# A hybrid decoder block on 8 cores: 26 leading products of ones, block 0 in halves, a new order of steps, one step handed from VectorE to ScalarE, h turned in three parts

## Chip, cores and metric

One Trainium2 chip, 8 cores, one program on all of them with no exchange between cores. The metric is the device time of the slowest core in microseconds (us), as the median of several executions. Each core computes the 128 rows of the output that are its own; the rows ahead of them are processed again on each core as far as the recurrences need them.

## The reference, cut to what matters

```python
n = rms_norm(x, norm_mix); z = n @ w_in            # q, k, v, g, u, q_m, gates
ret = retention(rope(q), rope(k), v)               # state over the earlier blocks of 128 rows
ret = ret * rsqrt(mean(ret**2)) * silu(g)
ssm = s5(u, ...)                                    # complex scan per group, Re(C x) + D u, gelu, GLU
mattn = softmax(q_m @ k_m.T / 8) @ v_m              # 256 rows of memory
merged = sig(g_R)*(ret@w_R) + sig(g_S)*(ssm@w_S) + sig(g_M)*(mattn@w_M)
h = x + merged @ w_out
# PEER: 8 heads, product keys 128x128, the best 16 experts of each head
q = rms_norm(h) @ w_q; s = q . keys; idx, w = top16(s)
h += sum(gelu(rms_norm(h) . u_exp[idx]) * w * v_exp[idx])
y = rms_norm(h)
```

x is 1024 x 1024 f32; w_in has 5632 columns; there are 16384 experts with a row of u and a row of v each.

## The kernel before

The rows are in 8 blocks of 128. Blocks 0 to 6 are the earlier ones of a core, block 7 (`OWN`) is its own. Matrices come as units of 1024 x 512. A product of f32 values is made of three bf16 products (`three`, L928 to L930): upper x upper, upper x lower, lower x upper part. The upper part of a weight is a bf16 copy by ScalarE, scaled by the norm's gain (step `split`, L754), its lower part the rest, by VectorE (L1288), one row group of 128 rows (a 256 KB load) at a time. For blocks of x the step `x` of VectorE (L1278) makes the lower part. Later weights (gates, q, g, br, out) are loaded in four pieces of 512 KB each, and the step `low` (L1292) makes the lower part of one piece.

**Order.** Each engine runs a list of steps written by hand: `PE_STEPS` (TensorE), `DVE_STEPS` (VectorE), `ACT_STEPS` (ScalarE), `POOL_STEPS` (GpSimd) and `SP_STEPS` (SyncE, which only issues loads). An engine waits in its own list on semaphores of the others. PSUM has two rings of banks: `main` (4 banks) and `misc` (3 banks); a step on TensorE takes the next bank once the step that had it before is read out. `MAIN_READER` and `MISC_READER` name who reads.

**Steps that matter here.** `pair k`, `pair v`, `pair u` are TensorE's first steps: blocks 0 and 1 against k, v and u together, row group by row group. `state b` adds block b's outer product to the retention state (L1025). `k b`, `v b`, `u b` are the projections of block b, 24 products each (N = 512, u: N = 256 for the earlier blocks). `s5 0` to `s5 4` on VectorE and ScalarE make the S5 tables; `bturn` and `lturn` turn them. `mv`, `mk`: the memory's values and keys, with `memrow` for its norms. `gm` and `carry` give the S5 state at the start of the own block, `uturn` turns the own block's u and memory query, and its reader makes the masked u (`um`), D u (`skip`) and `memory_q`. `bu` and `scan` are the own block's S5 scan. `br dh i` are the branch products, `gturn` turns the merged sum, `out` the output projection, `hturn` turns h, `wq` and `score2` make the queries and scores of PEER, and `sel` picks the experts.

**The rest.** For each of the 128 places, GpSimd issues an indirect load of 128 rows of 8 KB (1 MB, L702) into one of 12 buffers; VectorE makes the dot product (L1666), ScalarE the gelu and a diagonal matrix, TensorE adds the weighted v rows (L971). The first loads start when `sel 0` has written the first index.

## Time and profile before

| what | value |
|---|---|
| runs | 652.63, 653.03, 675.81 us; median 653.03 |
| profiled execution | 649.77 us, span of its slowest core 647.9 us |
| spans of all cores | 645.1 to 647.9 us |
| PE busy | 502.4 us (78%) |
| DVE busy | 456.2 us (70%) |
| ACT, POOL busy | 164.4 us, 168.4 us |
| HBM read | 190.95 MB, 296 GB/s over the span |

PE is TensorE, DVE VectorE, ACT ScalarE, POOL GpSimd, SP SyncE. Between the span and the execution's own time lie 1.9 us of start and end. Busy shares are means over stages with different limits, so the stages are read one by one.

### The profile page before, as it was taken

What the parts mean: (1) busy time and instruction counts of PE and PEld (TensorE: products, weight loads), DVE (VectorE), ACT (ScalarE), POOL (GpSimd) and SP (SyncE); (2) the same over time, 40 slices, a digit from 0 to 9 for tenths busy, and PEclk for the clock granted to TensorE, in tenths of its full rate; (3) what the DMA queues carried; (4) which work ended last, traced back from release to release, by engine and by line L of the source; (5) the groups of instructions that cost most, each with busy time, mean ns of one, the idle gap of its engine ahead of it and who ended that gap; (6) DMA issues with size and microseconds to landing.
All of it is one profiled execution on the core that took longest, in us unless ns stands there. A gap on an engine that the chain in (4) does not pass through costs nothing.

```text
span 647.9 us, 6554 instructions; the slowest of 8 cores (645.1 to 647.9 us)
## 1 busy us (share of the span) xinstructions
PE 502.4 (78%) x2035; PEld 256.3 (40%) x2054; DVE 456.2 (70%) x1221; ACT 164.4 (25%) x381; POOL 168.4 (26%) x179
## 2 busy tenths in 40 slices
PE   4999999999999988859838837738648639468874
PEld 1474586464455388624313313313213214123331
DVE  4959989799997965397684684594594595395444
ACT  4775842001142012322021021120120121121112
POOL 0025100001610023234414415225226224323300
PEclk9999999999999999988969869879889888977799
DMA  8995388355997959999999999999999999999993
GB/s 258 322 321 190 118 256 275 103 183 183 312 337 263 304 188 321 340 322 344 338 344 343 327 341 329 344 340 343 337 333 335 340 343 333 336 343 335 344 342 136
DMA packets 34595, 191.92 MB, mean 296 GB/s; under 512 B 3968, under 2 KB 4224, under 8 KB 17280
## 3 DMA queue, kind: packets, MB, share of 16 engines
q0 software_dynamic: 18432, 134.23, 60.9%
q1 hardware_dynamic: 15696, 56.66, 27.0%
q10 hardware_dynamic: 432, 0.61, 0.3%
q8 instruction: 17, 0.28, 0.2%
q14 instruction: 18, 0.15, 0.1%
HBM read 190.95 MB, written 0.52 MB: 296 GB/s over the span
## 4 chain that ended last, share of the span: by engine, by line
PE 37%; DVE 23%; DMA 23%; issue 11%; ACT 3%; POOL 1%; SPq 0%; POOLq 0%; DVEq 0%; ACTq 0%
DMA rows<-in_experts,idx 21%; PE main L971 9%; PE main L930 7%; PE main L928 7%; PE main L929 7%; PE main L1172 4%; DVE junk L1666 3%; DVE match L1652 1%; POOL rows L702 1%; DVE match L1653 1%; DVE chosen L1654 1%; DMA x_turned<-in_x_turned 1%; DVE wf L1292 1%; DVE ws L1485 1%; PE misc L1188 1%
## 5 line engine op out<-in xcount | busy, mean ns | idle before, releaser
L971 PE MATMUL main<-rows,diag 128*128 128x512 f32 x508 | 252.3, 657 | 119.0 <-ACT diag L729 119.0
L1666 DVE CUSTOM_DVE_ANT_0 junk<-rows,x_expert 128x1024 f32<-128x1024 f32 x128 | 153.9, 1224 | 118.4 <-DMA rows<-in_experts,idx 117.9
L971 PEld LDWEIGHTS main<-rows,diag 128*128 128x128 f32 x508 | 105.1, 212 | 266.3 <-ACT diag L729 140.4
L702 POOL DMA_INDIRECT rows<-in_experts,idx x128 | 134.9, 1054 | 251.4 <-PE main L971 190.8
L928 PE MATMUL main<-w,x_turned 128*128 128x512 bf16 (+1 forms) x187 | 66.4, 355 | 11.1 <-DVE w L1288 8.2
L930 PE MATMUL main<-w,x_turned 128*128 128x512 bf16 (+1 forms) x190 | 67.3, 354 | 0.2
L929 PE MATMUL main<-w,x_turned 128*128 128x512 bf16 (+1 forms) x188 | 66.7, 355 | 0.3
L902 ACT ACTIVATE gel<-hid 128x4 f32<-128x4 f32 (+2 forms) x37 | 7.6, 205 | 231.1 <-DVE hid L1666 231.1
L1292 DVE TENSOR_TENSOR wf<-wf 128x1024 bf16<-128x1024 f32 x44 | 56.7, 1358 | 0.3
L729 ACT ACTIVATE diag<-con,fac 128x128 f32<-128x128 f32 x127 | 41.0, 390 | 8.3 <-DVE fac L1246 8.3
L646 POOL TENSOR_SCALAR stat<-stat 128x1 f32<-128x1 f32 (+2 forms) x11 | 6.1, 558 | 116.4 <-ACT x_rows L748 53.6
L928 PEld LDWEIGHTS main<-w,x_turned 128*128 128x128 bf16 x192 | 19.0, 99 | 28.9 <-issue 9.9
L679 POOL TENSOR_TENSOR scan_tmp<-ws,etab 128x512 f32<-128x512 f32 x1 | 6.1, 6109 | 78.2 <-DVE ws L1485 78.2
L1172 PE MATMUL main<-h_t,wf 128*128 128x128 f32 x224 | 26.2, 275 | 0.0
L930 PEld LDWEIGHTS main<-w,x_turned 128*128 128x128 bf16 x192 | 19.1, 100 | 17.6 <-issue 1.7
L897 ACT ACT_TABLE_LOAD x8 | 10.3, 1283 | 61.6 <-DVE sel L1650 61.6
L1172 PEld LDWEIGHTS main<-h_t,wf 128*128 128x128 f32 x224 | 25.6, 192 | 0.0
L929 PEld LDWEIGHTS main<-w,x_turned 128*128 128x128 bf16 x192 | 19.0, 99 | 16.5 <-issue 1.1
L930 PE MATMUL main<-wf,own_hl 128*128 128x512 bf16 x56 | 21.7, 387 | 0.1
L1246 DVE TENSOR_TENSOR fac<-gel,wt 128x4 f32<-128x4 f32 (+2 forms) x37 | 6.0, 162 | 22.4 <-ACT gel L902 22.4
L929 PE MATMUL main<-wf,own_hl 128*128 128x512 bf16 x54 | 20.9, 387 | 0.4 <-issue 0.3
L928 PE MATMUL main<-wf,own_hl 128*128 128x512 bf16 x53 | 20.5, 387 | 0.0
(369 smaller groups left out, 602.9 us busy)
## 6 DMA issues: line engine op xcount, KB each, us to landing
wf<-in_weights SPq DMA_DIRECT2D x44, 512.0 KB, 8.1
wf<-in_weights SPq DMA_DIRECT2D x4, 2048.0 KB, 10.6
stage<-in_weights SPq DMA_DIRECT2D x20, 256.0 KB, 9.2
x_turned<-in_x_turned SPq DMA_DIRECT2D x8, 512.0 KB, 7.9
x_rows<-in_x_rows SPq DMA_DIRECT2D x8, 512.0 KB, 9.9
more_stage<-in_weights SPq DMA_DIRECT2D x12, 256.0 KB, 9.0
apart<-in_weights SPq DMA_DIRECT2D x4, 512.0 KB, 6.9
rows<-in_experts,idx POOLq DMA_INDIRECT x128, 21.8
```

What stands on the lines that cost most here:

```text
L702: pool.indirect_dma_start(buf[n % NBUF][:, :], None, ins["experts"], bass.IndirectOffsetOnAxis(idx[:, n:n + 1], 0)).then_inc(got[n % NBUF] ...
L729: act.activation(diag[:, n % 8, :], col("ident"), ACT.Copy, scale=fac[:, n:n + 1]).then_inc(diag_ready, 1)
L897: act.activation(wt[:, PK * hd:PK * hd + PK], fin[:, :], ACT.Exp, bias=sel1[:, hd, 0:1], scale=one(H_RS), accum_out=sel1[:, hd, 1:2]).then ...
L902: act.activation(gel[:, first:first + count], hid[:, first:first + count], ACT.Gelu_apprx_tanh).then_inc(gelued, 1)
L928: pe.matmul(ps, a(0), b(0), start=first, stop=False)
L929: pe.matmul(ps, a(0), b(1), start=False, stop=False)
L930: return pe.matmul(ps, a(1), b(0), start=False, stop=last)
L971: mm = pe.matmul(sum_ps[j][:, :], diag[:, n % 8, :], buf[n % NBUF][:, D + j * HALF:D + (j + 1) * HALF], start=False, stop=n == LAST - 1)
L1172: mm = pe.matmul(tile(ps, i), wq[hd // 2][:, kd, at:at + P], h_t[:, kd, :], start=kd == 0 and i == 0, stop=kd == KD - 1, skip_group_check= ...
L1188: mm = pe.matmul(tile(ps, i), q_t[s[1] % 2][:, i, :], keys[:, 2 * s[1] + i, :], start=True, stop=True)
L1292: tt(halves[:, :, :, 0], as_f32(s[1], s[2]), halves[:, :, :, 1], ALU.subtract).then_inc(low_ready, 1)
L1666: dve.tensor_tensor_reduce(junk[:, n % 2, :], buf[n % NBUF][:, 0:D], xe[:, :], 1.0, 0.0, ALU.mult, ALU.add, hid[:, n:n + 1]).then_inc(dott ...
```

## The change

- **Warming.** GpSimd sets a tile `warm` (128 x 512 bf16) to 1. TensorE multiplies it by itself 26 times (N = 512) into `state_ps` ahead of its first wait; nobody reads the result.
- **Block 0 in halves.** Its load becomes two of 256 KB (`first 0`, `first 1`), each with its own lower part on VectorE. Block 1's load comes after row groups 0 to 2 of k instead of ahead of row group 1. In `pair k`, TensorE takes row groups 0 to 2 for block 0 alone, then the same for block 1, then groups 3 to 7 for both.
- **Order.** The x values of blocks 3 and 4 are split ahead of the S5 tables' steps or of the memory's; `bturn` comes after `k 3`; `state 2` and `state 3` go between the memory's steps, `state 4` and the `lturn` steps between projections. On VectorE `s5 2`, `own`, `gate` pieces and others move, among them all four `low` of gate 3 from between `k 5` and `k 6` to behind `gm 1`.
- **uturn.** Read by ScalarE with seven ACTIVATEs in place of five VectorE instructions.
- **Branch stage.** One `low` of br 1 and one of out 0 go ahead of `br 0 2`, out of the places between the branch sums.
- **h.** `out 1` is added to h in two quarters, and `hturn` becomes three steps of 4, 2 and 2 tiles; `wq 0` follows in three parts.

```diff
+H_TILES = (range(0, 4), range(4, 6), range(6, 8))
 PE_STEPS = [
-    ("pair", "k"), ("pair", "v"), ("pair", "u"), ("state", 0), ("v", 2), ("state", 1), ("u", 2), ("k", 2), ("bturn",), ("k", 3),
-    ("v", 3), ("memrow",), ("v", 4), ("k", 4), ("mv",), ("mk",), ("state", 2), ("state", 3), ("u", 3), ("u", 4), ("lturn", 0), ("lturn", 1), ("state", 4),
-    ("lturn", 2), ("lturn", 3), ("v", 5), ("u", 5), ("v", 6), ("u", 6), ("k", 5), ("u", 7), ("k", 6), ("state", 5), ("gm", 0), ("gm", 1),
+    ("pair", "k"), ("pair", "v"), ("pair", "u"), ("state", 0), ("v", 2), ("state", 1), ("u", 2), ("k", 2), ("k", 3), ("bturn",),
+    ("v", 3), ("v", 4), ("memrow",), ("state", 2), ("k", 4), ("mv",), ("state", 3), ("mk",), ("u", 3), ("u", 4), ("v", 5), ("state", 4), ("u", 5),
+    ("lturn", 0), ("lturn", 1), ("v", 6), ("lturn", 2), ("lturn", 3), ("u", 6), ("k", 5), ("u", 7), ("k", 6), ("state", 5), ("gm", 0), ("gm", 1),
...
 DVE_STEPS = [
-    ("x", 0), *split("k", 0, 1), ("x", 1), *split("k", 1, 8), ("rope", 0), *split("v", 0, 5), ("k", 0), *split("v", 5, 8), ("k", 1),
-    *split("uq", 0, 8), ("x", 2), ("rope", 1), ("s5", 0), ("s5", 1), ("x", 3), ("memlo",), ("memdiag",), ("k", 2), ("x", 4),
-    *split("mem", 0, 3), ("s5", 2), ("k", 3), *split("mem", 3, 5), ("own",), *split("mem", 5, 8), ("bturn",), ("memrow",), ("s5", 3),
-    ("x", 5), ("own_low",), ("s5", 4), ("k", 4), ("mk",), *low(("gate", 0), 0, 4), ("mtab", 0), ("mtab", 1), ("x", 6), ("mtab", 2),
-    *low(("gate", 1), 0, 4), ("x", 7), ("cs", 7), *low(("gate", 2), 0, 4), ("k", 5), *low(("gate", 3), 0, 4), ("k", 6), ("uturn",),
-    ("gm", 0), ("gm", 1), *low("q", 0, 2), ("k", 7), ("gm", 2), ("gm", 3), ("gm", 4), *low("q", 2, 4), ("gm", 5), ("gm", 6), ("gm", 7),
+    ("first", 0), *split("k", 0, 1), ("first", 1), *split("k", 1, 3), ("x", 1), *split("k", 3, 8), ("rope", 0), *split("v", 0, 5), ("k", 0), *split("v", 5, 8), ("k", 1),
+    *split("uq", 0, 8), ("x", 2), ("rope", 1), ("s5", 0), ("x", 3), ("s5", 1), ("k", 2), ("x", 4), ("memlo",), ("memdiag",),
+    *split("mem", 0, 3), ("k", 3), *split("mem", 3, 8), ("bturn",), ("memrow",), ("s5", 2), ("k", 4), ("x", 5), ("own",), ("mk",), ("s5", 3),
+    ("own_low",), ("s5", 4), ("x", 6), *low(("gate", 0), 0, 4), ("mtab", 0), ("mtab", 1), ("mtab", 2),
+    ("x", 7), *low(("gate", 1), 0, 4), ("cs", 7), ("k", 5), *low(("gate", 2), 0, 4), ("k", 6), ("gm", 0), ("gm", 1), *low(("gate", 3), 0, 4), *low("q", 0, 2), ("k", 7), ("gm", 2), ("gm", 3), ("gm", 4), *low("q", 2, 4), ("gm", 5), ("gm", 6), ("gm", 7),
...
-    ("retained",), *low(("br", 0), 1, 3), ("rturn",), ("y",), *low(("br", 0), 3, 4), *low(("br", 1), 0, 3), ("glu",), ("br", 0, 2), *low(("br", 1), 3, 4),
-    ("br", 0, 1), *low(("out", 0), 0, 1), ("br", 0, 0), *low(("out", 0), 1, 2), ("br", 1, 2), ("gturn", 0), ("br", 1, 1), *low(("out", 1), 0, 1), ("br", 1, 0),
+    ("retained",), *low(("br", 0), 1, 3), ("rturn",), ("y",), *low(("br", 0), 3, 4), *low(("br", 1), 0, 4), ("glu",), *low(("out", 0), 0, 1), ("br", 0, 2),
+    ("br", 0, 1), ("br", 0, 0), *low(("out", 0), 1, 2), ("br", 1, 2), ("gturn", 0), ("br", 1, 1), *low(("out", 1), 0, 1), ("br", 1, 0),
...
 SP_STEPS = [
-    ("tokens", 0), *split("k", 0, 1), ("tokens", 1), *split("k", 1, 8), *split("v", 0, 8),
+    ("first", 0), *split("k", 0, 1), ("first", 1), *split("k", 1, 3), ("tokens", 1), *split("k", 3, 8), *split("v", 0, 8),
...
+        pool.memset(warm[:, :, :], 1.0)
         pool.memset(ones[:, :], 1.0)
...
+        pe.wait_ge(half_set, 1)
+        for _ in range(WARMING):
+            pe.matmul(state_ps[:, :], warm[:, 0, :], warm[:, :, :].rearrange("p a b -> p (a b)"), start=True, stop=True)
         pe.wait_ge(con_in, 16)
...
-                for kd in range(KD):
+                order = [(kd, b) for kd in range(KD) for b in range(2)]
+                if s[1] == "k":
+                    order = [(kd, b) for b in range(2) for kd in range(3)] + order[6:]
...
+            elif k == "uturn":
+                by_pe(act, s)
+                src = bank(s)
+                for ct in range(2):
+                    for half in range(2):
+                        act.activation(um[:, ct, half, :], src[:, ct * P:(ct + 1) * P], ACT.Copy, scale=col("group", half))
+                act.activation(memory_q[:, :, :], src[:, SW:2 * SW].rearrange("p (a t) -> p a t", a=2), ACT.Copy)
+                for ct in range(2):
+                    i = act.activation(skip[:, ct, :], src[:, ct * P:(ct + 1) * P], ACT.Copy, scale=col("d", ct))
...
             elif k == "out":
                 by_pe(dve, s)
-                cols = slice(s[1] * HALF, (s[1] + 1) * HALF)
-                out_done(s, tt(h[:, cols], bank(s), h[:, cols], ALU.add))
+                if s[1]:
+                    tt(h[:, HALF:HALF + SW], bank(s)[:, 0:SW], h[:, HALF:HALF + SW], ALU.add).then_inc(h_quarter, 1)
+                    out_done(s, tt(h[:, HALF + SW:], bank(s)[:, SW:], h[:, HALF + SW:], ALU.add))
```

ScalarE's list moves `v 4` and `mv` ahead of parts of the S5 tables in the same way.

## Rows read from the trace of the kernel before

**Rows 1.** Busy time by stage: PE, PEld, DVE, ACT, POOL, PEclk, DMA share, GB/s.
```profile
40.00:50.00 10.00, 9.89 (x62) 6.28 (x63) 2.75 (x22) 9.91 (x21) 1.12 (x4) 1.00 0.98 327
...
100.00:120.00 20.00, 19.89 (x116) 11.36 (x117) 19.21 (x21) 3.24 (x10) 0.00 (x0) 1.00 0.71 230
...
400.00:500.00 100.00, 64.05 (x130) 26.45 (x128) 63.60 (x211) 17.98 (x48) 34.26 (x33) 0.86 0.99 338
```

**Rows 2.** Timeline of the start: start us, us, what, idle before it and its releaser.
```profile
0.73 0.20 POOL L649 MEMSET ones<- 128x128 f32 x1 [0.29 <-POOLq L1774]
...
8.20 0.58 PE L928 MATMUL main<-w,x_turned 128*128 128x512 bf16 x1 [8.20 <-DVE w L1288]
...
9.54 1.31 DVE L1278 TENSOR_TENSOR x_turned<-x_turned 128x1024 bf16<-128x1024 f32 x1 [1.45 <-DMA x_turned<-in_x_turned]
10.14 1.38 ACT L754 ACTIVATE w<-stage,con 128x512 bf16<-128x512 f32 x2 [2.83 <-DMA stage<-in_weights]
...
10.91 0.61 PE L928 MATMUL main<-w,x_turned 128*128 128x512 bf16 x1 [1.28 <-DVE x_turned L1278]
...
16.43 0.47 PE L929 MATMUL main<-w,x_turned 128*128 128x512 bf16 x1
...
16.95 0.38 PE L928 MATMUL main<-w,x_turned 128*128 128x512 bf16 x1
...
17.17 0.38 PE L929 MATMUL main<-w,x_turned 128*128 128x512 bf16 x1
```

**Rows 3.** Timelines of PE and DVE from 36 to 57 us, then PE's waits to 270.
```profile
39.03 1.06 PE L1025 MATMUL state_ps<-v,kdec 128*128 128x128 f32 x8
...
54.40 0.63 PE L952 MATMUL misc<-con,bbar 128*128 128x128 f32 x4 [0.44 <-DVE near L1229]
56.07 0.39 PE L928 MATMUL main<-w,x_turned 128*128 128x512 bf16 x1 [1.05 <-DVE x_turned L1278]
```
```profile
48.76 0.17 DVE L1326 TENSOR_TENSOR small<-small 128x8 f32<-128x8 f32 x1 [5.90 <-ACT small L770]
```
```profile
PE main L928 <- issue: 0.4, 1, 0.4
```

**Rows 4.** DMA issues in 38.9 to 39.5 us: KB each, median us to landing.
```profile
x_turned<-in_x_turned SPq DMA_DIRECT2D x2, 512.0 KB, 7.6
```

**Rows 5.** Timeline of DVE from 110 to 153 us.
```profile
121.38 5.06 DVE L1292 TENSOR_TENSOR wf<-wf 128x1024 bf16<-128x1024 f32 x4
129.73 1.29 DVE L1413 TENSOR_TENSOR rot<-main,rope 128x512 f32<-128x512 f32 x2 [3.30 <-PE main L930]
...
132.13 0.76 DVE L1438 TENSOR_TENSOR um<-misc,con 128x256 f32<-128x256 f32 x2 [0.31 <-PE misc L952]
...
133.65 0.26 DVE L1455 CUSTOM_DVE_ANT_0 gm_junk<-misc,mtab 128x112 bf16<-128x112 f32 x1
...
152.72 0.69 DVE L1472 TENSOR_TENSOR prod_of<-misc,etab 128x512 f32<-128x512 f32 x1 [0.17 <-PE misc L1059]
```

**Rows 6.** Timeline of ACT: v of block 7, and a copy of 128x128 out of PSUM.
```profile
144.92 0.69 ACT L721 ACTIVATE v<-main,stat 128x512 f32<-128x512 f32 x1 [14.45 <-PE main L930]
...
232.02 0.28 ACT L881 ACTIVATE q_t<-main 128x128 f32<-128x128 f32 x1 [2.51 <-PE main L1163]
```

**Rows 7.** Timelines of DVE and PE from 203 to 230 us.
```profile
203.54 0.42 DVE L1549 SCALAR_TENSOR_TENSOR ssm<-ssm,misc 128x256 f32<-128x256 f32 x1 [1.44 <-ACT ssm L871]
...
205.76 0.69 DVE L1561 SCALAR_TENSOR_TENSOR merged<-sg,main 128x512 f32<-128x512 f32 x1 [1.01 <-PE main L930]
```
```profile
211.91 0.66 PE L952 MATMUL misc<-con,merged 128*128 128x128 f32 x4 [0.76 <-DVE merged L1566]
218.50 0.66 PE L952 MATMUL misc<-con,merged 128*128 128x128 f32 x4 [0.51 <-DVE merged L1566]
...
228.38 0.66 PE L952 MATMUL misc<-con,x_rows 128*128 128x128 f32 x4 [0.35 <-DVE x_rows L1579]
```

**Rows 8.** Timeline of POOL: the first indirect load.
```profile
235.02 1.22 POOL L702 DMA_INDIRECT rows<-in_experts,idx  x1 [4.62 <-DVE idx L1606]
```

More of the change, by code:

```diff
@@ L208 @@
                "br": "dve", "out": "dve", "wq": "act"}
-MISC_READER = {"bturn": "dve", "lturn": "act", "memrow": "dve", "uturn": "dve", "gm": "dve", "qkturn": "act",
+MISC_READER = {"bturn": "dve", "lturn": "act", "memrow": "dve", "uturn": "act", "gm": "dve", "qkturn": "act",
                "score": "dve", "mix": "dve", "rturn": "dve", "ascore": "act", "aturn": "act", "amix": "dve",
@@ L575, in _ @@
                 sp.dma_start(xf[b % NX][:, :, :], ins["x_turned"][b]).then_inc(xf_in[b % NX], 16)
+            elif k == "first":
+                rows = slice(KD // 2 * s[1], KD // 2 * (s[1] + 1))
+                sp.dma_start(xf[0][:, rows, :], ins["x_turned"][0, :, rows, :]).then_inc((first_in, xf_in[0])[s[1]], 16)
             elif k == "own":
@@ L981, in _ @@
                 banks = [free((s[1], b))[:, 0:cols] for b in range(2)]
-                for kd in range(KD):
+                order = [(kd, b) for kd in range(KD) for b in range(2)]
+                if s[1] == "k":
+                    order = [(kd, b) for b in range(2) for kd in range(3)] + order[6:]
+                for kd, b in order:
                     rows_ready(pe, unit, kd)
-                    for b in range(2):
-                        if s[1] == "k" and kd == 0:
-                            pe.wait_ge(x_split, b + 1)
-                        mm = three(banks[b], lambda i: halves(b)(kd, i), lambda i: weight(unit, kd, i, slice(0, cols)), kd == 0, kd == KD - 1)
-                        if kd == KD - 1:
-                            mm.then_inc(main_full, 1)
+                    if s[1] == "k" and (kd, b) in ((0, 0), (4, 0), (0, 1)):
+                        pe.wait_ge(x_split, {(0, 0): 1, (4, 0): 2, (0, 1): 3}[kd, b])
+                    mm = three(banks[b], lambda i: halves(b)(kd, i), lambda i: weight(unit, kd, i, slice(0, cols)), kd == 0, kd == KD - 1)
+                    if kd == KD - 1:
+                        mm.then_inc(main_full, 1)
             elif k in ("u", "k", "v"):
@@ L1149, in _ @@
             elif k == "hturn":
-                read_out(pe, ("out", s[1]))
-                turn(s, [tile(h, 4 * s[1] + i) for i in range(4)])
+                if s[1] == 1:
+                    pe.wait_ge(h_quarter, 1)
+                else:
+                    read_out(pe, ("out", min(s[1], 1)))
+                turn(s, [tile(h, i) for i in H_TILES[s[1]]])
             elif k == "wq":
@@ L1157, in _ @@
                 if hd == 0:
-                    for kh in range(2):
-                        read_out(pe, ("hturn", kh))
+                    for part, tiles in enumerate(H_TILES):
+                        read_out(pe, ("hturn", part))
                         for i in range(2):
-                            for kd in range(4 * kh, 4 * kh + 4):
+                            for kd in tiles:
                                 mm = pe.matmul((ps, state_ps)[i][:, 0:P], wq[0][:, kd, P * i:P * i + P], h_t[:, kd, :], start=kd == 0, stop=kd == KD - 1)
-                            if kh == 1:
+                            if part == len(H_TILES) - 1:
                                 mm.then_inc((q0_full, main_full)[i], 1)
@@ L1274, in _ @@
             k = s[0]
-            if k == "x":
+            if k == "first":
+                rows = slice(KD // 2 * s[1], KD // 2 * (s[1] + 1))
+                dve.wait_ge((first_in, xf_in[0])[s[1]], 16)
+                tt(xh[0][:, rows, :, 0], xf[0][:, rows, :], xh[0][:, rows, :, 1], ALU.subtract).then_inc(x_split, 1)
+            elif k == "x":
                 b = s[1]
@@ L1431, in _ @@
                                mem_rs[:, :].unsqueeze(1).to_broadcast([P, 2, MEM]), ALU.mult))
-            elif k == "uturn":
-                by_pe(dve, s)
-                dve.wait_ge(sq_done, NORM_NO[HB - 2])
-                group = col("group").unsqueeze(2).to_broadcast([P, 2, P])
-                for ct in range(2):
-                    tt(um[:, ct, :, :], bank(s)[:, ct * P:(ct + 1) * P].unsqueeze(1).to_broadcast([P, 2, P]), group, ALU.mult)
-                for ct in range(2):
-                    ts(skip[:, ct, :], bank(s)[:, ct * P:(ct + 1) * P], col("d", ct), None, ALU.mult)
-                i = dve.tensor_copy(memory_q[:, :, :], bank(s)[:, SW:2 * SW].rearrange("p (a t) -> p a t", a=2))
-                out_done(s, i)
             elif k == "gm":
```

40 lines of the change are left out of this document (22 added, 18 removed).

## The prediction

> **What bounds the kernel now.** I read the spans first: the eight cores agree within 3 us, so the slowest stands for all. The table of stages comes next [rows 1]. It shows two kernels in one. From about 240 us to the end the DMA engines are busy 0.99 of the time at 338 GB/s while PE and DVE have a third of their time free: 128 indirect loads of 1 MB pass, and nothing before them can make them shorter. Ahead of that, to about 230 us, PE is busy 19.9 of 20 us in stages like 100 to 120, and DVE 19.2. So the end is "first indirect load" plus a constant, and a change of the first part is worth what it takes from the 235.0 us at which that load is issued [rows 8]. The change touches nothing behind it.
>
> Then the timelines, in the order of the change, looking only at the idle time in square brackets and at who ended it.
>
> **The start.** PE's first product starts at 8.20, three are made, then PE waits for block 1's lower part until 10.91 [rows 2]. From 10.91 the products follow at 0.42 us each, which is 512 columns at 1.2 GHz, the lower of the two levels; the 14th of them is at 16.43, and from 16.95 to 17.17 the step is 0.22 us, the upper level. The granted clock of the table reads 1.00 here all the same, so I go by the step. 17 products are thus started by 16.43 of the 48 of pair k; the other 31 at 0.216 end it at 23.4.
> New start: the memsets that PE waits for end near 1.4 us (0.73 for the first of them before [rows 2], and the new one is four times as long in elements). 26 products cost 26 x 0.427 = 11.1 us if the clock stays low throughout and 26 x 0.216 = 5.6 if it rose at once. The row that is nearest: before, the clock had risen 5.5 us after an unbroken run began (10.91 to 16.43), or 8.2 us after the first product. That makes 13 products at 0.43 and 13 at 0.22 (8.4 us, end 9.8) or 19 and 7 (9.6 us, end 11.0).
> The real work does not wait long for that. Block 1 now lands in the place of row group 2 of k. Before, groups 1 and 2 were both there when ACT ran them back to back from 10.14 [rows 2], so block 1 is there at about 10.9 and its lower part, 1.3 us, at 12.2. Block 0's nine products (1.9 us) from 9.8 to 11.0 end at 11.7 to 12.9. The 39 that remain take 8.4 us from 12.2 to 12.9: pair k ends at 20.6 to 21.3 in place of 23.4. **PE leads by 2.1 to 2.8, I take 2.5.** At 327 GB/s [rows 1] a row group of 256 KB arrives every 0.8 us and ScalarE copies two in 1.38 [rows 2]; PE needs 1.3 for each, so the supply holds from there. In v and u it was PE that ended last before, and DVE has a lead there that 2.5 us do not use up.
> The Trainium skill (TensorE: Matmul & The Clock Gate, part 1) says that the low-clock start costs a stretch of time and not a number of matmuls, and that its length varies from run to run; by that the warming's worth differs between runs, and within the two ends above. The Trainium skill (DMA: Bandwidth & Descriptors, the fixed cost of a DMA) speaks against halving block 0's load, about 2 us fixed for each DMA. By that rule alone the second half would come up to 2 us later; an estimate by that page would put pair k's start at most there, still ahead of block 1. No row before has the two halves, so this stays outside the sum.
>
> **36 to 56 us.** The 48 products of v and of u end at 39.03, where `state 0` starts [rows 3]. Between there and 56.07 PE makes 15.3 us of work (v 2 and k 2 24 x 0.216 each, u 2 half of that, two state steps of 0.9, `bturn` 0.5) and loses 1.8: `bturn` waits 0.44 for the S5 values, then `k 3` waits 1.05 for block 3's lower part, which DVE makes only after `s5 1` [rows 3]; the rest is the start of those instructions. DVE itself had stood still 5.90 us for ScalarE ahead of `s5 1` (ended at 48.76) [rows 3]. The change puts the copy of block 3 (1.3 us) in that hole. Block 3's load is issued when pair u is done and landed 7.6 us later, at 46.5 [rows 4]. The DMA engines are full here, 0.98 from 40 to 50 [rows 1], so a release 2.5 us sooner does not bring it sooner; DVE copies from 46.5 to 47.7 and starts `s5 1` then, against 46.2 at which ScalarE would let it. PE needs block 3 after `k 2`, which ended at about 53.9 before (54.40 less 0.44) [rows 3] and now at 51.4. Both stalls go: **+1.8**. What is late next is `s5 1`, 1.5 us later than it could be, and it feeds `bturn` (53.0, wanted at 56.5) and DVE's own queue. A further 0.4 of issue time of PE, ahead of `u 3` [rows 3], may go. Lead of PE: 2.5 + 1.8 + 0.4 = **4.7**, with ends 3.9 and 5.2. State products and turns that change places cost nothing: their inputs (`v` and `k` two steps back) are ready, and the PSUM rings give each its bank after a read of at least four steps back.
>
> **What DVE makes of the lead.** From 60 to 152 us DVE is the second limit, and here is the catch. Before, DVE worked off gate 3's four pieces (5.06) and then waited 3.30 for `k 6` until 129.73 [rows 5]. From there to `scan 0` at 152.72 it had 22.99 us: 1.52 for `uturn` (132.13 to 133.65), waits of 0.31, 0.22 and 0.17, the rest work [rows 5]. Now gate 3's pieces stand behind `k 6`. From `k 6` to `scan 0` DVE has 22.99 - 1.52 - 0.70 + 5.0 = 25.8 us. PE finishes `k 6` at 129.7 - 4.7 = 125.0; DVE, by its own queue (5.0 less ahead of it, the waits for block 3 and for `mk` in it), is there at some 122, so it waits again. `scan 0` starts at 125.0 + 25.8 = 150.8: **1.9 us sooner**. So every us of PE's lead counts here, but 5.0 of it is paid back. From 152.72 to 184 DVE runs without a wait before and does the same work after, so 1.9 passes through; PE, which leads by more, waits for it there.
>
> **uturn on ScalarE.** Seven ACTIVATEs: a copy of 128x128 out of PSUM took 0.28, one of 128x512 0.69 [rows 6]; six of the first kind and one between the two are 2.0 to 2.4 us. ScalarE had 14.45 us idle ahead of v of block 7 [rows 6]; queued behind are only that and gate 0's tanh, and `bu 0` needs the masks 20 us later. Cost 0; without that cover it would be 2 us on `bu 0`.
>
> **Branch stage.** DVE waits 1.44 for the GLU's tanh and 1.01 for the first branch product [rows 7]. Two `low` of 1.3 us move into those holes; the second overhangs by 0.3. In return the sums of half 0 follow one another, and PE's waits of 0.76 and 0.51 for the merged sums [rows 7] shrink: from 2 x 1.3 - 0.3 on DVE's side, but PE's own products then bound. PE gains at most 1.27, I take **1.1** (ends 0.5 and 1.3).
>
> **h in parts.** `hturn` waited 0.35 for h [rows 7]. The quarters let the second turn start 0.3 sooner, but DVE pays one more instruction (0.1) before the first h_t, on which `wq 0` waits. Between -0.3 and +0.2: 0.
>
> **Sum.** 1.9 + 1.1 = 3.0 us off the first indirect load, 235.0 to 232.0, and the same off the end. The profiled execution took 649.77 and would take 646.8. The runs shown have their median at 653.0 and the lowest at 652.6, 3 above the profiled one. I carry the sum over to them: 653.0 - 3.0 = 650.0 and 652.6 - 3.0 = 649.6, and take 649.8. Bounds of the terms: PE's lead from 3.9 to 5.2 moves the sum from -0.8 to +0.5, the branch stage from -0.6 to +0.2, h from -0.2 to +0.3: a gain of 1.4 to 4.0.
>
> **Rivals.**
> (a) *PE's full lead comes through.* If the 5.0 of gate 3 cost nothing, because PE and not `scan 0` sets the time further on (DVE's pieces being needed late, at gate 3's own products), 4.7 + 1.1 = 5.8 is gained: 647.0. For it: PE's 19.9 of 20 [rows 1] against DVE's 19.2. Against it: DVE's unbroken chain from 152.7 on. Chance 0.15.
> (b) *DVE eats it.* Waits for block 3 and `mk`, which stand early in DVE's list, push DVE past 125 at `k 6`; each us beyond is lost, and 1.9 becomes 0 at 127. Only the branch stage stays: 651.9. For it: DVE at 19.2 of 20 [rows 1]. Against: gate 3's 5 us are out of that stretch. Chance 0.2.
> (c) *Slower: the warming does not reach the clock.* If the clock is still low when the 26 end, they end at 1.4 + 11.1 = 12.5, and pair k starts there instead of 9.8, with steps of 0.43 until about 16.5: 9 of them, then 39 at 0.216, end 24.9, 1.5 later than before. The lead at `k 6` is -1.5 + 2.2 = 0.7, `scan 0` comes 2.1 later than before, the branch stage gives back 1.1: 654.0. It decides where the lead at `k 6` falls below 5.0 - 2.2 - 1.1 = 1.7, that is pair k's end later than 23.9. Against: before, 14 products sufficed. Chance 0.08.
> (d) *Slower: the clock falls again.* PE is up after the warming and then stops up to 1 us for block 1; if the step goes back to 0.43, pair k ends as late as in (c): 654.0. The wait of 1.05 at 56.07 left the step at 0.22 afterwards, against it. Chance 0.02. The Trainium skill (TensorE: Matmul & The Clock Gate, HAM oscillation) tells of kernels in which a wait for data between two groups of products lets the clock fall each time.
>
> **How the numbers follow.** Forecast 0.55, (a) 0.15, (b) 0.2, (c) 0.08, (d) 0.02. The forecast's own span, 649.0 to 651.6, and (a) and (b) with them, and a scatter of medians of about 1, give 646.5 to 652.9, outside of which lie (c), (d) and the far end of (a). 2% is 13 us, about what a measurement of this kernel can tell from no change, and no case comes near it: within 2% 0.96, faster by more 0.02, slower by more 0.02.
>
> **What the changed profile would show.** 26 products from 1.4 us, the step turning from 0.43 to 0.22 within them; block 1's lower part near 12.2; `state 0` at 36.5; no wait of PE at `k 3` and `bturn`; DVE waiting at block 3 (some 5 us, ended by DMA), at `mk` and at `k 6` near 125; `scan 0` near 150.8; waits at `gturn` under 0.3; the first indirect load at 232.0. The prediction is wrong if the first indirect load moves and the end does not, if `k 6` finds DVE late, or if the step is still 0.43 when pair k starts.

## The result, and the profile after

| | before | after |
|---|---|---|
| median of 9 executions each | 652.63 us | 650.03 us |
| lowest | 651.53 us | 647.77 us |
| profiled execution | 649.77 us | 650.77 us |
| ratio of the times | 1 | 0.9956, 95% interval 0.9938 to 0.9974 |

The change takes 2.9 us (1.7 to 4.0; 0.4%) off, where 3.0 were forecast. The highest execution of each (675.81 and 687.87 us) belongs to a slower state of the chip and is not in the ratio. The profiled execution of before happened to be a low one, that of after a middling one, so these two alone would say "1.0 slower". The first thing to see is in the spans of the cores of after:

```profile
core 0: 642.1 us, clock 0.909
core 1: 644.2 us, clock 0.911
core 2: 643.1 us, clock 0.909
core 3: 648.9 us, clock 0.909
core 4: 644.9 us, clock 0.911
core 5: 641.5 us, clock 0.910
core 6: 643.4 us, clock 0.907
core 7: 646.2 us, clock 0.916
```

Before, they lay within 2.8 us; now within 7.4. The mean fell from 646.8 to 644.3, while the slowest core is 1.0 longer. So I read the same milestones on every core of both traces (starts in us, from the timelines of the cores one by one):

```
                    before: mean (min to max)   after: mean (min to max)   forecast
state 0             37.97 (37.13 to 39.03)      37.05 (35.63 to 39.43)     36.5
DVE at k 6          128.65 (127.80 to 129.73)   125.48 (123.67 to 127.94)  125.0
scan 0              151.64 (150.78 to 152.72)   150.90 (149.05 to 153.37)  150.8
first indirect load 233.99 (233.13 to 235.02)   232.15 (230.28 to 234.64)  232.0
```

The forecasts stand beside means here, but they were worked out for core 4, the slowest core of before.

Two groups of cores make the spread. Cores 0, 2, 5 and 6 have their first indirect load at 230.3 to 230.9, cores 1, 3, 4 and 7 at 233.1 to 234.6. Behind that load both kernels take 411 to 415 us on any core (412.8 in the mean before, 412.2 after), so the end still is "first indirect load plus a constant", but the constant differs between cores by more than the whole change: core 3 is the slowest because its rest takes 414.9 us, though core 7 has the latest first load.

Core 3 is the slowest of after and the default of the views that follow. Its stages, with the columns of [rows 1]:

```profile
40.00:50.00 10.00, 10.00 (x63) 6.26 (x62) 5.81 (x23) 9.79 (x21) 1.77 (x6) 1.00 0.99 332
...
400.00:500.00 100.00, 66.98 (x126) 27.73 (x125) 63.27 (x211) 17.98 (x48) 33.89 (x32) 0.81 0.99 337
```

DVE's 5.81 of 10 us from 40 to 50 where it had 2.75 [rows 1] is work moved into the hole; the stage of the indirect loads moves 337 GB/s where it was 338. Now the start, PE's timeline of core 3, against [rows 2]:

```profile
1.49 7.15 PE L995 MATMUL state_ps<-warm 128*128 128x512 bf16 x26 [1.49 <-POOL stat L657]
10.11 0.38 PE L946 MATMUL main<-w,x_turned 128*128 128x512 bf16 x1 [1.47 <-issue]
...
11.78 0.39 PE L946 MATMUL main<-w,x_turned 128*128 128x512 bf16 x1 [0.86 <-DVE w L1316]
...
14.34 0.38 PE L946 MATMUL main<-w,x_turned 128*128 128x512 bf16 x1 [0.81 <-DVE x_turned L1306]
...
38.70 1.06 PE L1048 MATMUL state_ps<-v,kdec 128*128 128x128 f32 x8
```

The 26 products take 7.15 us, less than the 11.1 that 26 steps of 0.427 make, so the clock rose within them, and pair k starts with steps of 0.22 (10.11, 10.32, 10.54). But PE stands three times: 1.47 us ahead of pair k, 0.86 for a row group of k, and 0.81 for block 1, until 14.34. From there to `state 0` it never waits again: 24.36 us. VectorE's timeline of the same core shows why, and what came of the rest:

```profile
7.06 0.74 DVE L1302 TENSOR_TENSOR x_turned<-x_turned 128x512 bf16<-128x512 f32 x1 [7.06 <-DMA con<-in_con]
...
12.88 1.31 DVE L1306 TENSOR_TENSOR x_turned<-x_turned 128x1024 bf16<-128x1024 f32 x1 [0.23 <-DMA x_turned<-in_x_turned]
...
48.12 1.35 DVE L1306 TENSOR_TENSOR x_turned<-x_turned 128x1024 bf16<-128x1024 f32 x1 [3.71 <-DMA x_turned<-in_x_turned]
...
87.72 0.69 DVE L1458 TENSOR_TENSOR km<-main,mem_rs 128x512 f32<-128x512 f32 x1 [3.61 <-PE main L948]
...
101.12 1.40 DVE L1306 TENSOR_TENSOR x_turned<-x_turned 128x1024 bf16<-128x1024 f32 x1 [3.38 <-DMA x_turned<-in_x_turned]
...
127.39 1.26 DVE L1441 TENSOR_TENSOR rot<-main,rope 128x512 f32<-128x512 f32 x2
...
152.78 0.71 DVE L1489 TENSOR_TENSOR prod_of<-misc,etab 128x512 f32<-128x512 f32 x1
```

The lower part of block 1 is made from 12.88 to 14.19, not from 10.9 to 12.2. At 127.39, `k 6`, there is no bracket: VectorE arrives late. PE was done with `k 6` when it started the next state product:

```profile
126.81 1.05 PE L1048 MATMUL state_ps<-v,kdec 128*128 128x128 f32 x8
```

The same moment on core 2, one of the early cores:

```profile
123.67 1.29 DVE L1441 TENSOR_TENSOR rot<-main,rope 128x512 f32<-128x512 f32 x2 [1.43 <-PE main L948]
```

There VectorE is early and waits 1.43, as forecast. From `k 6` to `scan 0` it is 25.4 us on both kinds of core (127.39 to 152.78). ScalarE takes over `uturn` in three groups, the four `um`, `memory_q` and the two of `skip`:

```profile
129.40 1.14 ACT L873 ACTIVATE um<-misc,con 128x128 f32<-128x128 f32 x4 [1.66 <-PE misc L970]
130.41 0.40 ACT L874 ACTIVATE memory_q<-misc 128x256 f32<-128x256 f32 x1
130.68 0.65 ACT L876 ACTIVATE skip<-misc,con 128x128 f32<-128x128 f32 x2
```

`bu 0`, which needs them, starts on PE at 149.56 without a wait.

The branch stage, VectorE's rows against those of [rows 7]:

```profile
203.69 0.42 DVE L1566 SCALAR_TENSOR_TENSOR ssm<-ssm,misc 128x256 f32<-128x256 f32 x1 [0.22 <-ACT ssm L889]
...
206.07 0.67 DVE L1578 SCALAR_TENSOR_TENSOR merged<-sg,main 128x512 f32<-128x512 f32 x1
```

and PE's, with the eight turns of h (now one run of eight without a wait), then POOL's first load against [rows 8]:

```profile
211.14 0.60 PE L970 MATMUL misc<-con,merged 128*128 128x128 f32 x4
...
217.29 0.66 PE L970 MATMUL misc<-con,merged 128*128 128x128 f32 x4
...
226.22 1.45 PE L970 MATMUL misc<-con,x_rows 128*128 128x128 f32 x8
227.92 1.13 PE L1189 MATMUL main<-h_t,wf 128*128 128x128 f32 x8 [0.25 <-DVE h_t L1604]
```

```profile
234.04 1.22 POOL L709 DMA_INDIRECT rows<-in_experts,idx  x1 [4.78 <-DVE idx L1626]
```

All four waits of [rows 7] ahead of the turn of h (1.44, 1.01, 0.76, 0.51) are gone or at 0.22. From `scan 0` to the first load it is 81.25 us, against 82.35 before.

### The profile page after: what moved, and what is told of

Read it like the earlier page. It is cut to its first block, busy times and chain, and to the rows that moved or that the text cites. A ratio compares the mean times of both kernels' runs of the same rounds, so it can differ in the third digit from the quotient of the medians.

```text
span 648.9 us, 6633 instructions; the slowest of 8 cores (641.5 to 648.9 us)
## 1 busy us (share of the span) xinstructions
PE 516.4 (80%) x2080; PEld 263.1 (41%) x2080; DVE 454.9 (70%) x1219; ACT 166.9 (26%) x388; POOL 177.6 (27%) x180
## 4 chain that ended last, share of the span: by engine, by line
PE 34%; DVE 26%; DMA 25%; issue 12%; ACT 2%; SPq 1%; POOL 0%; POOLq 0%; DVEq 0%
DMA rows<-in_experts,idx 22%; PE main L989 11%; PE main L946 5%; PE main L947 5%; PE main L948 5%; DVE wf L1320 4%; PE main L1196 4%; DVE junk L1686 3%; DMA stage<-in_weights 2%; DMA x_turned<-in_x_turned 2%; DVE match L1672 1%; DVE match L1673 1%; DVE chosen L1674 1%; DVE gm_junk L1472 1%; PE misc L1212 1%
## 5 line engine op out<-in xcount | busy, mean ns | idle before, releaser
L989 PE MATMUL main<-rows,diag 128*128 128x512 f32 x508 | 258.4, 670 | 112.2 <-ACT diag L736 112.2
L989 PEld LDWEIGHTS main<-rows,diag 128*128 128x128 f32 x508 | 107.4, 216 | 263.2 <-ACT diag L736 133.9
L709 POOL DMA_INDIRECT rows<-in_experts,idx x128 | 136.5, 1067 | 252.0 <-PE main L989 200.6
L1196 PE MATMUL main<-h_t,wf 128*128 128x128 f32 x224 | 28.1, 288 | 0.0
L1196 PEld LDWEIGHTS main<-h_t,wf 128*128 128x128 f32 x224 | 27.5, 204 | 0.0
L946 PE MATMUL main<-wf,own_hl 128*128 128x512 bf16 x56 | 21.7, 388 | 0.0
L948 PE MATMUL main<-wf,own_hl 128*128 128x512 bf16 x56 | 21.7, 387 | 0.0
L947 PE MATMUL main<-wf,own_hl 128*128 128x512 bf16 x56 | 21.7, 387 | 0.0
```

The source lines that it names most:

```text
L709: pool.indirect_dma_start(buf[n % NBUF][:, :], None, ins["experts"], bass.IndirectOffsetOnAxis(idx[:, n:n + 1], 0)).then_inc(got[n % NBUF] ...
L946: pe.matmul(ps, a(0), b(0), start=first, stop=False)
L947: pe.matmul(ps, a(0), b(1), start=False, stop=False)
L948: return pe.matmul(ps, a(1), b(0), start=False, stop=last)
L989: mm = pe.matmul(sum_ps[j][:, :], diag[:, n % 8, :], buf[n % NBUF][:, D + j * HALF:D + (j + 1) * HALF], start=False, stop=n == LAST - 1)
L1196: mm = pe.matmul(tile(ps, i), wq[hd // 2][:, kd, at:at + P], h_t[:, kd, :], start=kd == 0 and i == 0, stop=kd == KD - 1, skip_group_check= ...
```

## The experiments

Twelve kernels, each set against the kernel before on the same chip. "Worth" is what the ratios say in us. Two of the twelve are the changed kernel itself. Milestones are means over the eight cores of each profile. The three profiles of the changed kernel have `state 0` at 37.05, 37.29 and 37.78 and the first load at 232.15, 232.51 and 233.06, so a difference of under 0.7 us between two profiles says little. Stretches between two milestones say more: `k 6` to `scan 0` repeats within 0.1, and `scan 0` to the first load is 81.25, 81.47 and 81.24 (in the second, two cores took 82.0 and 82.1, the other six at most 81.34).

**1. The change once more**, beside the first experiments. No edit.

> The changed kernel as it is, as the yardstick for the other kernels of this series. Both theories: ratio 0.9956 to the kernel before, the first indirect load at 230.3 us on the cores whose loads come early and at 233 to 235 us on those whose loads come late.

Measured: 653.46 against 656.18 us, ratio 0.9951 [0.9933, 0.9968], 3.2 us. The result repeats, and so do the two groups: the first load is at 230.6 to 231.1 on four cores and at 233.1 to 235.6 on the others.

**2. Without the warming.**

```diff
-WARMING = 26
+WARMING = 0
```

> The changed kernel without the 26 leading products. Theory A (the clock is what the warming buys): pair k starts when its data are there, near 8 to 10 us, with steps of 0.43 us, so state 0 comes 1.5 to 2.5 us later than with the warming; every core waits at k 6 for PE then, scan 0 is 1 to 2.5 us later and so is the end: 651 to 652.5. Theory B (the start is bound by the loads of block 1 and row groups 3 and 4, and the clock is up anyway before they are all there): state 0 moves by less than 0.7 us and the end by less than 0.5.

Measured: 653.64 against 656.18 us, 0.9960 [0.9945, 0.9976], against 0.9951 with it. The warming is worth 0.6 us at the point and nothing that can be told from zero; my 1.5 to 2.5 fell. PE's timeline of core 4 shows the slow products all the same:

```profile
10.07 0.58 PE L946 MATMUL main<-w,x_turned 128*128 128x512 bf16 x1 [10.07 <-DVE w L1316]
10.45 0.63 PE L947 MATMUL main<-w,x_turned 128*128 128x512 bf16 x1
...
15.57 0.62 PE L947 MATMUL main<-w,x_turned 128*128 128x512 bf16 x1
...
16.24 0.38 PE L946 MATMUL main<-w,x_turned 128*128 128x512 bf16 x1
```

14 products at about 0.43, but not one wait behind 10.07: most of the slow steps fill the time that products at 0.22 spend waiting for block 1. What is slow after block 1 is ready (13.23) does cost: `state 0` is at 38.96 here, and at 37.51 on core 4 of the changed kernel, where block 1 was ready at 13.35. It is at 37.46 in the mean of the eight cores.

**3. The warming alone**, in the kernel before.

```diff
+WARMING = 26
+    warm = at("lam", 4096, "warm", [P, 4, P], BF16)
+        pool.memset(warm[:, :, :], 1.0)
+        pe.wait_ge(half_set, 1)
+        for _ in range(WARMING):
+            pe.matmul(state_ps[:, :], warm[:, 0, :], warm[:, :, :].rearrange("p a b -> p (a b)"), start=True, stop=True)
```

> The kernel before plus the 26 leading products, nothing else. Theory A: 14 products at 0.43 become products at 0.22, 2.5 to 3 us less to state 0. Of this, k 3's wait for block 3's lower part takes back what PE is earlier (its lower part comes after s5 1, whose chain over ScalarE starts with pair u), so about 2 us are left at k 6, where DVE waited 3.3 us: scan 0 and the end 2 us earlier, 650.7. Theory B: pair k is paced by loads, less than 1 us at state 0 and less than 0.7 at the end.

Measured: 654.93 against 656.18 us, 0.9975 [0.9961, 0.9989], 1.6 us (0.7 to 2.6). `state 0` at 37.33 is 0.6 earlier than before, where theory A had 2.5 to 3 and theory B less than 1; the 1.6 at the end lies between their 2 and 0.7. PE is done with `k 6` 0.4 earlier, and from `k 6` to `scan 0` it is 22.99 as before, so here what is left of PE's lead comes through. On core 0 PE waits 2.38 us for block 1, until 12.65, and its next products have steps of 0.43 again until 18.17: `state 0` comes at 40.91 there, later than on any core of before (39.03).

**4. The old start, warming kept**: block 0 in one load, block 1 ahead of row group 1, products alternating.

```diff
 DVE_STEPS = [
-    ("first", 0), *split("k", 0, 1), ("first", 1), *split("k", 1, 3), ("x", 1), *split("k", 3, 8),
+    ("x", 0), *split("k", 0, 1), ("x", 1), *split("k", 1, 8),
 SP_STEPS = [
-    ("first", 0), *split("k", 0, 1), ("first", 1), *split("k", 1, 3), ("tokens", 1), *split("k", 3, 8),
+    ("tokens", 0), *split("k", 0, 1), ("tokens", 1), *split("k", 1, 8),
-                    order = [(kd, b) for b in range(2) for kd in range(3)] + order[6:]
+                    order = order
```

> The changed kernel with the loads, the splits and the product order of the start as before (block 0 whole, block 1 ahead of row group 1, the blocks alternating in all row groups), the warming kept. Theory A: the data order is worth little once the clock is up, since PE waits for the same block 1 and row groups: state 0 within 0.7 us of the changed kernel. Theory B: the new order delays block 1 by two row groups and saves nothing, or it is what spreads the cores (state 0 from 35.6 to 39.4 us over the cores against 37.1 to 39.0 before): with the old order the spread is 2 us or less and the slowest core is faster by about 1 us.

Measured: 653.80 us, 0.9955 [0.9937, 0.9973]: no difference from the change. `state 0` at 37.66, from 36.18 to 41.66 over the cores. So theory A holds, and theory B's spread of 2 us or less does not: the new order is not what spreads the cores. The latest is core 2, where PE waits 3.38 us for block 1 and then makes its products at 0.43 again from 13.67 to 18.74.

**5. Both undone**, old start and no warming.

```diff
-WARMING = 26
+WARMING = 0
 (and the edit of the old start)
```

> The changed kernel with the start wholly as before: old load, split and product order, and no leading products. The two parts alone made little difference (mean of state 0 over the cores 37.5 us without the warming and 37.7 us with the old order, against 37.0 to 37.8 in three profiles of the changed kernel). Theory of two covers (either part alone hides the low clock, since both put the ramp beside the loads): with both gone state 0 comes at 38 us on average as in the kernel before, scan 0 at 151.8 or later, the end about 1 us later, ratio 0.997 to 0.998. Theory of the loads (the start was never worth more than the loads allow): state 0 within 0.4 us of the changed kernel, ratio 0.9955.

Measured: 650.29 against 651.89 us, 0.9979 [0.9970, 0.9989]. `state 0` at 38.25. Each alone cost at most 0.6 at the point, both together about 1.4 (0.9979 less the mean of the change's three, 0.9957; the interval overlaps two of the three). That is what the theory of two covers says, but the margin is thin, and by `state 0` the two parts nearly add up: 0.4 and 0.6 alone, 1.2 together. So it is not shown that one covers for the other. What the traces do show is how the two parts work (means over the cores, us):

```
                       block 1's lower part ready   from there to state 0   state 0
before                 10.99                        26.98                   37.97
warming alone          11.29                        26.05                   37.33
both undone            10.98                        27.27                   38.25
old start, warming     11.53                        26.13                   37.66
new start, no warming  12.73                        24.73                   37.46
changed kernel         12.80                        24.25                   37.05
```

The new order makes block 1 ready 1.3 to 1.8 us later and leaves less work for the time after it; the slow products fall in part into the wait for it. What the rest of the change is worth without them is 1.4 us (0.7 to 2.0).

**6. Gate 3's four `low` ahead of `k 6` again**, the test of "5.0 is paid back".

```diff
-    *low(("gate", 2), 0, 4), ("k", 6), ("gm", 0), ("gm", 1), *low(("gate", 3), 0, 4), *low("q", 0, 2), ("k", 7),
+    *low(("gate", 2), 0, 4), *low(("gate", 3), 0, 4), ("k", 6), ("gm", 0), ("gm", 1), *low("q", 0, 2), ("k", 7),
```

> The changed kernel with gate 3's four low pieces ahead of k 6, as before. Prediction's theory (each piece behind k 6 costs 1.25 us on cores where DVE waits for PE there, nothing where DVE is late): DVE has 20.4 us from k 6 to scan 0 instead of 25.4 and comes to k 6 5.0 us later, at 127.3 on cores that waited 1.3 us (123.7 at PE). scan 0 at 147.8 there (1.3 earlier) and unchanged where DVE did not wait, so the slowest core and the time stay: within 0.3 us. Rival (PE sets scan 0 itself, its own products from k 6 to bu 0 take 23 us): scan 0 at least 23 us after PE's end of k 6.

Measured: 652.90 against 652.10 us, 1.0018 [1.0006, 1.0029]. The whole gain is lost, and 1.2 us more (0.4 to 1.9); against the change's own 0.9957 the move back costs 4.0 us. That is a miss of the expectation. VectorE's timeline of core 1:

```profile
119.03 9.91 DVE L1320 TENSOR_TENSOR wf<-wf 128x1024 bf16<-128x1024 f32 x8
128.84 1.26 DVE L1441 TENSOR_TENSOR rot<-main,rope 128x512 f32<-128x512 f32 x2
...
139.97 1.29 DVE L1441 TENSOR_TENSOR rot<-main,cs 128x512 f32<-128x512 f32 x2 [4.79 <-PE main L948]
```

and PE's of the same core, with the start of `k 7`:

```profile
124.10 1.05 PE L1048 MATMUL state_ps<-v,kdec 128*128 128x128 f32 x8
...
130.95 2.07 PE L1048 MATMUL state_ps<-v,kdec 128*128 128x128 f32 x8 [4.29 <-DVE kdec L1454]
132.82 0.63 PE L946 MATMUL main<-w,x_turned 128*128 128x512 bf16 x1
...
136.53 0.38 PE L946 MATMUL main<-w,x_turned 128*128 128x512 bf16 x1
```

PE is done with `k 6` at 124.1, VectorE comes 4.7 late. The next state product needs the `kdec` that VectorE makes from `k 6`, and PE waits 4.29 for it, with `k 7` queued behind. So VectorE, having caught up, waits 4.79 for `k 7`. I had counted the 5 us once on VectorE; placed ahead of `k 6` they stop PE as well.

The wait also costs PE its clock, which the expectation had not counted. The eight state products take 2.07 us where they took 1.05 at 124.10, and `k 7` starts with steps of 0.43 (132.82, 133.24, 133.67) and is back at 0.22 only from 136.53; the granted clock is 0.50 from 130 to 135. It is so on all eight cores, after waits of 4.0 to 5.1 us: from that state product to the `gm` products behind `k 7` it is 8.6 us in the mean, against 6.2 in the changed kernel. So about 2.3 of the 4.0 us are the clock's, an estimate from these two figures. From `k 6` to `scan 0` it was 24.3 to 26.0, not 20.4.

**7. uturn on VectorE again**, with its five instructions behind `k 6`.

```diff
-    ("k", 6), ("gm", 0),
+    ("k", 6), ("uturn",), ("gm", 0),
-MISC_READER = {... "uturn": "act", ...
+MISC_READER = {... "uturn": "dve", ...
```

> The changed kernel with uturn read by VectorE as before. Prediction's theory: k 6 to scan 0 grows from 25.4 to 26.9 us, scan 0 and the end 1.5 us later: 651.5. Rival (hidden by another wait before scan 0): less than 0.5 us.

Measured: 650.77 against 652.10 us, 0.9985 [0.9971, 1.0]; the change's three ratios mean 0.9957, so the move is worth 1.8 us at the point, though the intervals overlap. The stretch is clearer: `k 6` to `scan 0` is 26.9 to 27.4, 27.2 in the mean, in place of 25.4. That is 1.8 more, the 1.52 and the wait of 0.31 ahead of it [rows 5].

**8. The old branch order.**

```diff
-    *low(("br", 1), 0, 4), ("glu",), *low(("out", 0), 0, 1), ("br", 0, 2), ("br", 0, 1), ("br", 0, 0),
+    *low(("br", 1), 0, 3), ("glu",), ("br", 0, 2), *low(("br", 1), 3, 4), ("br", 0, 1), *low(("out", 0), 0, 1), ("br", 0, 0),
```

> The changed kernel with the two low pieces of the branch stage between the branch sums, as before. Prediction's theory: scan 0 to the first indirect load grows from 81.2 to 82.3 us, the end 1.1 us later: 651.1; PE waits again at both gturn steps (0.76 and 0.51). Rival (h in parts gave it): it stays at 81.2.

Measured: 650.45 against 652.10 us, 0.9983 [0.9971, 0.9995]; `scan 0` to first load 82.56 in place of 81.25, so 1.3 us (1.7 by the ratios). PE's waits at the two `gturn` steps are back (0.75 and 0.51 on core 0).

**9. h in halves**, two steps of `hturn`, one add.

```diff
-H_TILES = (range(0, 4), range(4, 6), range(6, 8))
+H_TILES = (range(0, 4), range(4, 8))
```

> The changed kernel with h and hturn in halves, as before. Prediction's theory: no change, scan 0 to the first indirect load 81.2 us within 0.2. Rival: it is what gave the 1.1 us, so it grows to 82.3.

Measured: 648.61 against 652.10 us, 0.9948 [0.9928, 0.9968]; `scan 0` to first load 81.03 in place of 81.25, on every core between 80.98 and 81.07. h in parts costs 0.2 us in this stretch, too little for the ratios to show.

**10. The waits filled.** In the change VectorE waits 3.61 at `mk` and 3.38 ahead of block 6 (above), and then has 5.0 us of gate 3 behind `k 6`. Gate 0's pieces go into those waits, and three of gate 3's ahead of `k 6`.

```diff
-    ("own",), ("mk",), ("s5", 3),
-    ("own_low",), ("s5", 4), ("x", 6), *low(("gate", 0), 0, 4),
+    ("own",), *low(("gate", 0), 0, 2), ("mk",), ("s5", 3),
+    ("own_low",), ("s5", 4), *low(("gate", 0), 2, 4), ("x", 6),
-    *low(("gate", 2), 0, 4), ("k", 6), ("gm", 0), ("gm", 1), *low(("gate", 3), 0, 4),
+    *low(("gate", 2), 0, 4), *low(("gate", 3), 0, 3), ("k", 6), ("gm", 0), ("gm", 1), *low(("gate", 3), 3, 4),
```

> The changed kernel with DVE's holes filled: gate 0's pieces 0 and 1 ahead of mk (where DVE waited 3.1 to 3.6 us for PE), pieces 2 and 3 ahead of x 6 (where it waited 3.4 us for the load of block 6), and gate 3's pieces 0 to 2 ahead of k 6. Theory (the lead of PE is eaten by DVE's own idle time and by gate 3's pieces behind k 6): DVE saves up to 5 us ahead of k 6, reaches it when PE does, and needs 21.6 us from there; PE's own 23 us from k 6 to bu 0 then bind, so scan 0 is about 23 us after PE's k 6, 146.7 on early cores and 149.6 on late ones, 2.4 to 3 us less than in the changed kernel, and the end too: 647.2. Rival (scan 0 is not what sets the end, or the loads are): less than 1 us.

**11. The change, beside it.** No edit.

> The changed kernel as it is, on the chip of this series, as the yardstick: 649.5 to 650.5.

Measured: 649.77 against 655.78 us, 0.9913 [0.9899, 0.9927], for the filled one; 653.02 us, 0.9965 [0.9952, 0.9978], for the change. The 647.2 and the 649.5 to 650.5 that were expected are missed as times, the kernel before taking 655.78 here; the ratios are what counts. Their intervals are apart: 3.3 us more, where 2.4 to 3 were expected. VectorE's timeline of core 4 of the filled kernel:

```profile
82.01 2.66 DVE L1320 TENSOR_TENSOR apart<-apart 128x1024 bf16<-128x1024 f32 x2
...
85.07 0.69 DVE L1458 TENSOR_TENSOR km<-main,mem_rs 128x512 f32<-128x512 f32 x1 [0.40 <-PE main L948]
...
95.13 2.60 DVE L1320 TENSOR_TENSOR apart<-apart 128x1024 bf16<-128x1024 f32 x2
97.62 1.36 DVE L1306 TENSOR_TENSOR x_turned<-x_turned 128x1024 bf16<-128x1024 f32 x1
...
115.78 8.77 DVE L1320 TENSOR_TENSOR wf<-wf 128x1024 bf16<-128x1024 f32 x7
124.46 1.26 DVE L1441 TENSOR_TENSOR rot<-main,rope 128x512 f32<-128x512 f32 x2
...
132.94 1.29 DVE L1441 TENSOR_TENSOR rot<-main,cs 128x512 f32<-128x512 f32 x2 [0.93 <-PE main L948]
```

The wait at `mk` is 0.40, that at block 6 gone, `k 6` is met at 124.46 all the same, and `scan 0` follows 23.0 later in place of 25.4. Three of the four pieces that stopped PE in the kernel with gate 3 ahead stand in the same place here and do little harm, because VectorE has made as many others 30 us earlier: PE waits 1.25 for `kdec` on core 5, 0.16 on core 1 and not at all on the rest, and its clock stays up.

**12. Filled, and h in halves.** Both edits.

> The kernel with DVE's holes filled, and h and hturn in halves again, the part that cost 0.2 us from scan 0 to the first indirect load (81.0 against 81.2). Theory: both add up, first indirect load 0.2 us earlier than with the holes filled alone, ratio 0.9910 to the kernel before. Rival: no difference to 0.9913 that can be measured, which the timing alone cannot exclude; the 81.0 us in the profile decide.

Measured: 646.64 against 651.89 us, 0.9916 [0.9901, 0.9932]; `scan 0` at 148.32, first load at 229.33, 81.0 between them where the filled kernel has 81.2. So the profile shows the 0.2 us, as expected; in the ratio the halves of h add nothing that shows. Both filled versions beat the change and the kernel before by a clear interval.

## Why the prediction was right, and which of its steps were not

**What bounds the kernel: right.** The end moved with the first indirect load, and what follows it kept its length in the mean (412.8 and 412.2 us). The sentence that a measurement can tell about 2%, 13 us, was wrong: the intervals here are some 1.2 us to either side.

**The start, a lead of 2.5 us: the term that was mis-sized.** `state 0` came 0.9 us earlier in the mean, not 2.5. The step that failed is "the real work does not wait long for that ... its lower part, 1.3 us, at 12.2". I had read one core of before and took it for all. Two things follow. Block 1's lower part is ready at 12.80 in the mean, not at 12.2; from there to `state 0` it is 24.2 to 24.5 on every core, as my 36.5 implies (24.3), so this accounts for the 0.6 by which the mean misses 36.5. The other 1.1 is that core 4, from whose 39.03 I took the 2.5, was the latest of before, with the most slow products; the mean was 37.97. By core, the lower part of block 1 is there at 11.4 to 12.1 on cores 0, 2, 5 and 6, whose `state 0` is at 35.6 to 36.2 (better than my 36.5), and at 13.3 to 15.0 on cores 1, 3, 4 and 7, with `state 0` at 37.5 to 39.4. The loads pace pair k, and a faster PE only waits: core 3 stands 0.86 and 0.81. Why the loads come late on four cores stays open. The slowest core gained nothing at the start (39.03 to 39.43). The experiments agree: undoing the warming or the new order alone costs 0 to 0.6 us, undoing both 1.4. The warming itself ended at 8.6 to 10.2, on five cores ahead of my 9.8 to 11.0: it had fewer slow products in it there than I took.

**The stalls at `k 3` and `bturn`, 2.2: right and somewhat small.** Neither has a bracket after, and from `state 0` to PE's end of `k 6` it took 90.5 before and 88.0 after in the mean (2.5), 2.65 less on the early cores. VectorE waits for block 3's load, ended by DMA, 3.71 on core 3 and 5.1 in the mean, of the "some 5" forecast.

**`k 6` to `scan 0`, 25.8: right, 25.4 measured.** PE's lead at `k 6` was 3.4 in the mean, not 4.7 (the start's shortfall, less what the stalls gave more), of which 2.4 were paid back and 0.2 lost to VectorE's late arrival: `scan 0` came 0.7 earlier in the mean where I forecast 1.9. The sentence "5.0 of it is paid back" stands as a sum, but not as the fault of the move: ahead of `k 6` the same pieces cost the whole gain, since PE's next state product waits for VectorE there and the wait costs the clock. I had not followed `kdec` back to PE.

**Rival (b), VectorE late at `k 6`: true on half of the cores.** That was one of my own signs that the prediction is wrong. Cores 1, 3, 4 and 7 come to it at 126.4 to 127.9 without a wait (core 0 just as PE ends). Being late cost little, as PE had ended only 0.6 earlier (126.81 against 127.39), and 0.2 of that is there before too.

**uturn: right**, free on ScalarE (1.14, 0.40 and 0.65 make 2.2 us, of the 2.0 to 2.4 that I had) and worth 1.8, against 1.52 and the wait ahead of it in the sum. **Branch stage, 1.1: 1.3 by its own undoing. h, 0: a cost of 0.2.** Together 1.1, as forecast.

**Rival (a)** did not happen: `scan 0` set the time. **Rival (c)** did not either, the step being 0.22 at pair k's start on all eight cores. **Rival (d)**, to which I gave 0.02, happened on one core of eight. The table by stage and PE's timeline of core 7:

```profile
12.00:16.00 4.00, 3.40 (x9) 1.04 (x10) 2.87 (x4) 0.74 (x2) 0.00 (x0) 0.57 0.99 321
```

```profile
10.59 0.38 PE L946 MATMUL main<-w,x_turned 128*128 128x512 bf16 x1 [1.37 <-issue]
...
12.07 0.44 PE L946 MATMUL main<-w,x_turned 128*128 128x512 bf16 x1 [0.68 <-DVE w L1316]
12.31 0.63 PE L947 MATMUL main<-w,x_turned 128*128 128x512 bf16 x1
...
15.17 0.58 PE L946 MATMUL main<-w,x_turned 128*128 128x512 bf16 x1 [0.52 <-DVE x_turned L1306]
...
15.84 0.38 PE L948 MATMUL main<-w,x_turned 128*128 128x512 bf16 x1
```

After waits of 1.37 and 0.68 us the step is 0.43 from 12.31 on, the lower level, and 0.22 again from 15.84; the granted clock of the stretch is 0.57. It hides partly under the wait for block 1. The same fall is in both other profiles of the changed kernel, after waits of 2.50 us (core 2 of experiment 1, slow until 18.18) and 2.47 us (core 0 of experiment 11), where `state 0` comes at 40.84 and 40.69. From block 1's lower part to `state 0` it is 25.7 and 25.9 us there and 24.2 on most cores, so the fall cost 1.5 to 1.7 on these cores, (d)'s full price; on core 7 it cost 0.2 (24.4). In each of the three profiles it is the core with the latest `state 0`, never earlier than the 39.03 of before. The time still fell by 3.2 and 2.3 us in those two experiments, so (d) did not decide it, but its chance was set far too low. The Trainium skill (TensorE: Matmul & The Clock Gate, HAM oscillation) tells of a clock that falls in the waits for data between groups of products. Core 7 agrees, and so do all cores of experiment 6, while core 3, with waits of 1.47, 0.86 and 0.81, kept its 0.22 throughout, as the other six did. What sets core 7 apart from core 3 is not shown.

**The sum.** 0.7 and 1.1 make 1.8 of the first load in the mean of the profiled executions, and 1.8 is what it moved (233.99 to 232.15). The time moved 2.9 (1.7 to 4.0). The 1.1 between them has a likely source: the profile of before was a low execution, 2.9 below its median, and I have its milestones only from that one. On the chip of experiments 6 to 9 the kernel before has a mean span of 647.8 us over the 26 executions in the ratio, and the four profiles taken there, of changed kernels, spend 412.5 to 412.8 us behind the first load. That puts its first load at 235.1, an estimate, 1.1 later than the 233.99 of the one profile. No second profile of before shows it. That the total met the forecast of 3.0 so closely is luck: measured by the one profile, the steps add up to 1.8. In short: the mechanism at the branch stage, at uturn and at the stalls was right with its sizes, the start was a third of what I gave it.

## What to carry to other kernels

A place where a step is cheap to move is found by asking who waits for its engine next: the same 5 us of VectorE cost nothing in its own waits (3.3 us gained), 2.4 us behind `k 6`, and 4.0 more ahead of it without that filling, where the other engine's next input hung on them. More than half of those 4.0 was not the wait but the slow products after it, so a wait of TensorE is priced with the clock that it may cost, 2.3 us here after 4.0 to 5.1 us of waiting. Read the landing times of the first loads on every core before pricing a start; one core's are not the others'. And when two parts of a change shorten the same stretch, undo both at once as well as each alone: here each alone stayed within the noise and only both together gave a figure, 1.4 us.
